# First norm on token rows, one step for group A's meta queries, and all low parts of the output units on VectorE

### What does this kernel compute?

```python
meta = jnp.broadcast_to(meta_tokens[None], (B, 16, 1024))
h_res = jnp.concatenate([meta, x], axis=1)            # 16 + 256 tokens
for l in range(2):
    h = rmsnorm(h_res, g_mix[l])
    qa, ka, va, qb, kb, vb, uc = jnp.split(h @ w_in[l], splits, axis=-1)
    qa, ka, qb, kb = per-head rmsnorm of each
    o_a = sliding_window_attention(qa, ka, va, sinks[l], table_a)   # A: 8 heads, 2 of keys
    o_b = diff_attention(qb, kb, vb, table_b, lam, g_out[l], ...)   # B: 4 heads, 2 softmaxes each
    o_c = multiscale_pool(uc, w_pool[l], pool_scale[l])             # C: windows 2, 4, 8, 16
    h_res = h_res + jnp.concatenate([o_a, o_b, o_c], -1) @ w_out[l]
    h = rmsnorm(h_res, g_ffn[l])
    h_res = h_res + (swiglu if l == 0 else moe_swiglu)(h, ...)
return h_res[:, 16:]
```

### Which lines change?

The first norm of layer 0 is computed on token rows (squares summed along the free axis, two token tiles and the meta tokens), and the scaled rows are transposed; the plain transposes into X move between the first projections. GpSimd rounds the first unit. Constants and parameters that are needed later are loaded behind the first weight chunk. Query tiles are taken in the opposite order; group A's meta queries of layer 0 are one unit of all eight heads. Keys are doubled (`kd`) after `qb1` rather than after all projections. ScalarE rounds four output units during the last projections and four in steps 1, 3, 5, 7; VectorE makes all eight low parts, four before the first step and four in steps 2, 4, 6, 8; GpSimd has the pooled channels alone. Probabilities are copied with one instruction where two stood.

```diff
 def query_tiles(l):
-    return [META, REAL0, REAL1] if l < DEPTH - 1 else [REAL0, REAL1]
+    return [REAL1, REAL0, META] if l < DEPTH - 1 else [REAL1, REAL0]
 ...
+            for h in ([ALL] if (g, qt) == ("A", META) else range(n))]
 # first_products, TensorE
                 for k in range(KT):
+                    if norm_no == 0 and k + AHEAD < KT:
+                        turn_scaled(k + AHEAD)
 # projections, TensorE
                     project(l, name)
+                    if l == 0 and name in BESIDE:      # qa2, qa3, ka0, va0
+                        turn_two(2 * BESIDE.index(name))
 ...
+                    if l == 0 and name == "qa1":
+                        distances()
                     waiting = name if normed(name) or name in VALUES else None
+                    if name == KEYS_DOUBLED:           # qb1
+                        drained(pe, ("z", l, "ka0"))
+                        for i in range(2):
+                            key = ("kd", l, i)
 ...
 # scores_of, TensorE
+                if h == ALL:
+                    for j in range(A_HEADS // 2):
+                        cols = o[:, 2 * N_META * j:2 * N_META * (j + 1)].rearrange("p (i k) -> p i k", i=2)
+                        kv = j // 2
+                        ins = pe.matmul(cols, q_a[:, j, t0:t1], k_pad[:, 2 * kv:2 * kv + 2, k0:k1], ...)
 # values_of, TensorE
+                if h == ALL:
+                    drained(pe, ("vrep",))
+                    close(pe.matmul(ob[:, 0:A_HEADS * HD], probs_t[:, n % 2, 0:P], v_heads, ...), okey)
 # ScalarE, first_norm and steps
+                nc.scalar.activation(unit_rows[:, 0, :], x_rows[:, 0, :], ACT.Square,
+                                     accum_out=row_sum[:, 0:1]).then_inc(rows_summed, 1)
 ...
+                    if name in ("vb1", "uc0"):
+                        for i in range(2):
+                            round_out_unit(l, i + 2 * (name == "uc0"))
 ...
-                    if n in range(1, 2 * SLOTS + 1):
-                        m = OUT_UNITS[l][n - 1]
-                        act.wait_ge(ring_full[(m // 2) % TRUNK_RING], 16 * (m // 2 // TRUNK_RING + 1))
-                        nc.scalar.copy(out_unit(l, n - 1)[0], trunk_weights(m)).then_inc(unit_rounded, 1)
+                    if n % 2 and n // 2 < SLOTS:
+                        round_out_unit(l, SLOTS + n // 2)
 # VectorE
+            def split_out_unit(l, i):
+                n = OUT_UNITS[l][i]
+                hi, lo = out_unit(l, i)
+                dve.wait_ge(unit_rounded, n + 1)
+                V.tensor_tensor(lo, trunk_weights(n), hi.bitcast(F32), ALU.subtract).then_inc(unit_split, 1)
 ...
+            def first_norm():
+                V.tensor_tensor_reduce(unit_rows[0:N_META, 2, :], x_meta[0:N_META, :], ..., row_sum[0:N_META, 2:3])
 ...
+                    V.tensor_scalar(unit_rows[:, 0, cols], x_rows[:, 0, cols], row_std[:, 0:1], None, ALU.mult)
 ...
+                dve.wait_ge(unit_split, OUT_UNITS[l][0])
+                for i in range(SLOTS):
+                    split_out_unit(l, i)
 ...
+                    if n and n % 2 == 0 and n // 2 <= SLOTS:
+                        split_out_unit(l, SLOTS + n // 2 - 1)
 # GpSimd
+            pool.wait_ge(ring_full[0], 16)
+            G.tensor_copy(t_hi[:, 0, :], trunk_weights(0)).then_inc(unit_rounded, 1)
             split_unit(0)
 ...
-                out_units(l, range(SLOTS))
 ...
-                out_units(l, range(SLOTS, 2 * SLOTS))
```

More of the change, by code:

```diff
@@ L136, in bias_column @@
     return TOKENS[REAL1][0] - TOKENS[qt][0]
+ALL = "all"
 def units(l):
-    return [(g, qt, h) for g, n in (("A", A_HEADS), ("B", B_HEADS)) for qt in query_tiles(l) for h in range(n)]
+    return [(g, qt, h) for g, n in (("A", A_HEADS), ("B", B_HEADS)) for qt in query_tiles(l)
+            for h in ([ALL] if (g, qt) == ("A", META) else range(n))]
 LAG = 3
 PROJECTIONS = ["qa0", "qa1", "qa2", "qa3", "ka0", "va0", "qb0", "qb1", "kb0", "kb1", "vb0", "vb1", "uc0", "uc1"]
+AHEAD = 3
+BESIDE = ["qa2", "qa3", "ka0", "va0"]
+KEYS_DOUBLED = "qb1"
 CHUNK_ENDS = ["qa1", "qa3", "va0", "qb1", "kb1", "vb1", "uc1"]
@@ L238, in add @@
     def add(key):
-        held = key[0] in ("o", "ms")
+        held = key[0] in ("o", "ms", "xt", "dist", "kd") or key == ("z", 0, "qa0")
         b = 6 + turn[1] % 2 if held else turn[0] % 6
@@ L243, in add @@
         of[key] = (b, used[b])
-    for k in range(KT):
-        add(("xt", k))
-    add(("dist",))
+    for k in range(AHEAD):
+        add(("xs", k))
     for l in range(DEPTH):
-        add(("ms", l, 0))
+        if l:
+            add(("ms", l, 0))
         waiting = None
@@ L252, in plan_banks @@
             add(("z", l, name))
+            if l == 0 and name == PROJECTIONS[0]:
+                for k in range(AHEAD, KT):
+                    add(("xs", k))
+            if l == 0 and name in BESIDE:
+                for k in range(2):
+                    add(("xt", 2 * BESIDE.index(name) + k))
+            if l == 0 and name == "qa1":
+                add(("dist",))
             if waiting:
@@ L266, in plan_banks @@
                 add(("pt", l, o))
-            if v and v[2] == 0:
+            if v and v[2] in (0, ALL):
                 add(("o", l, v[:2]))
@@ L556, in build @@
         bias_loaded = sem("bias_loaded")
+        gains_loaded = sem("gains_loaded")
+        meta_summed = sem("meta_summed")
+        meta_std = sem("meta_std")
+        meta_inverse = sem("meta_inverse")
+        rows_summed = sem("rows_summed")
+        rows_std = sem("rows_std")
+        rows_inverse = sem("rows_inverse")
+        meta_scaled = sem("meta_scaled")
+        rows_scaled = [sem(f"rows_scaled{t}") for t in range(2)]
         squared = sem("squared")
@@ L569, in build @@
         sink_exp = sem("sink_exp")
+        meta_low = sem("meta_low")
+        meta_total = sem("meta_total")
         probs_mixed = sem("probs_mixed")
@@ L846, in _, with turn_tokens, turn_scaled, turn_two @@
             ident = const("ident")
-            pe.wait_ge(x_loaded, 32)
-            pe.wait_ge(consts_loaded, 16)
-            for k in range(KT):
-                key = ("xt", k)
-                o = open_job(key)
[L853 to L867, removed]
+            def turn_tokens(o, meta, rows, k):
+                cols = slice(k * P, (k + 1) * P)
+                pe.transpose(o[:, 0:16], meta[0:N_META, cols], ident[0:N_META, 0:N_META])
+                pe.transpose(o[:, 16:144], rows[:, 0, cols], ident)
+                return pe.transpose(o[:, 144:272], rows[:, 1, cols], ident)
+            def turn_scaled(k):
+                half = k // (KT // 2)
+                pe.wait_ge(meta_scaled, half + 1)
+                for t in range(2):
+                    pe.wait_ge(rows_scaled[t], half + 1)
+                close(turn_tokens(open_job(("xs", k)), unit_rows[:, 2, :], unit_rows[:, 0:2, :], k), ("xs", k))
+            pe.wait_ge(consts_loaded, 16)
+            for k in range(AHEAD):
+                turn_scaled(k)
+            def turn_two(first):
+                pe.wait_ge(meta_loaded, 16)
+                pe.wait_ge(x_loaded, 16)
+                for k in (first, first + 1):
+                    close(turn_tokens(open_job(("xt", k)), x_meta, x_rows, k), ("xt", k))
+            def distances():
+                pe.wait_ge(dist_loaded, 48)
+                key = ("dist",)
+                o = open_job(key)
+                close(pe.matmul(o[0:N_BIAS, 0:N_DIST], tab[0:N_BUCKETS, :], hot[0:N_BUCKETS, :], start=True,
+                                stop=True), key)
             def project(l, name):
@@ L907, in scores_of @@
                 k0, k1 = TOKENS[kts[0]][0], TOKENS[kts[-1]][1]
+                if h == ALL:
+                    key = ("s", l, u, 0)
+                    o = open_job(key)
+                    for j in range(A_HEADS // 2):
+                        cols = o[:, 2 * N_META * j:2 * N_META * (j + 1)].rearrange("p (i k) -> p i k", i=2)
+                        kv = j // 2
+                        ins = pe.matmul(cols, q_a[:, j, t0:t1], k_pad[:, 2 * kv:2 * kv + 2, k0:k1], start=True, stop=True)
+                    close(ins, key)
+                    return
                 for i in range(1 + (g == "B")):
@@ L944, in values_of @@
                 ob = ps[bank_of[okey][0]]
-                if h == 0:
+                if h in (0, ALL):
                     open_job(okey)
                 drained(pe, ("pt", l, u))
+                if h == ALL:
+                    drained(pe, ("vrep",))
+                    close(pe.matmul(ob[:, 0:A_HEADS * HD], probs_t[:, n % 2, 0:P], v_heads, start=True, stop=True), okey)
+                    return
                 vcol = HD * (h // 4) if g == "A" else 2 * HD + B_V * h
@@ L975, in _ @@
                     project(l, name)
+                    if l == 0 and name in BESIDE:
+                        turn_two(2 * BESIDE.index(name))
+                    if l == 0 and name == "qa1":
+                        pe.wait_ge(all_consts_loaded, 16)
```

(133 more changed lines are left out.)

99 lines of the change are left out of this document (56 added, 43 removed).

### What did one profiled run look like?

One profiled execution on the slowest core, in us unless ns is written; L12 is line 12 of the kernel. 1 busy time (PEld: TensorE's weight loads), 2 busy tenths in 40 slices (PEclk: granted clock), 3 DMA queues, 4 the chain that ended last, 5 costly groups with the idle time before them and its releaser, 6 DMA issues.

```text
span 1498.3 us, 22841 instructions
## 1 busy us (share of the span) xinstructions
PE 1436.6 (96%) x7760; PEld 1230.8 (82%) x7760; DVE 1188.3 (79%) x1500; ACT 1015.1 (68%) x1347; POOL 107.1 (7%) x106
## 2 busy tenths in 40 slices
PE   6989899999888899999999999999999999999998
PEld 5878799999877788888878878878878887887886
DVE  5767555544757599999889989899988898998898
ACT  4465444433564487777877777878778878777875
POOL 0470000000153010000000000000000000000010
PEclk8989999999999999999999999999999999999999
DMA  9800596455310599999999999999999999999980
GB/s 324 199 1 2 211 371 191 158 180 178 123 66 1 195 401 393 393 397 394 393 389 396 375 357 393 364 363 392 375 361 376 388 366 368 386 372 357 395 313 30
DMA packets 207464, 437.75 MB, mean 292 GB/s; under 512 B 7016, under 2 KB 55316, under 8 KB 207400
## 3 DMA queue, kind: packets, MB, share of 16 engines
q1 hardware_dynamic: 200688, 412.18, 76.0%
q0 software_dynamic: 6160, 23.26, 4.4%
q10 hardware_dynamic: 552, 1.47, 0.3%
HBM read 420.54 MB, written 16.34 MB: 292 GB/s over the span
## 4 chain that ended last, share of the span: by engine, by line
PE 64%; DVE 3%; issue 2%; ACT 1%; DVEq 0%; ACTq 0%
PE bank L1190 14%; PE bank L1188 14%; PE bank L1189 13%; PE bank L1215 6%; PE bank L1217 6%; PE bank L1216 6%; PE bank L1200 1%; ACT w_hi L1469 1%; DVE te_lo L1842 0%; PE bank L1156 0%; PE bank L1002 0%; PE bank L1005 0%; PE bank L1004 0%; DVE w_lo L1799 0%; DVE hid_lo L1914 0%
## 5 line engine op out<-in xcount | busy, mean ns | idle before, releaser
L1799 DVE TENSOR_TENSOR w_lo<-ring,w_hi 128x1024 fp32r<-128x1024 f32 x672 | 798.6, 1221 | 96.0 <-ACT w_hi L1469 81.7
L1469 ACT CAST w_hi<-ring 128x1024 fp32r<-128x1024 f32 x672 | 699.7, 1053 | 172.9 <-PE bank L1190 95.0
L1188 PE MATMUL bank<-w_hi,te_hi 128*128 128x512 f32 x896 | 353.5, 395 | 1.5 <-DVE te_lo L1842 1.2
L1190 PE MATMUL bank<-w_hi,te_lo 128*128 128x512 f32 x896 | 350.0, 391 | 0.0
L1189 PE MATMUL bank<-w_lo,te_hi 128*128 128x512 f32 x896 | 349.0, 390 | 0.0
L1188 PEld LDWEIGHTS bank<-w_hi,te_hi 128*128 128x128 f32 x896 | 168.3, 188 | 35.8 <-DVE te_lo L1842 1.4
L1190 PEld LDWEIGHTS bank<-w_hi,te_lo 128*128 128x128 f32 x896 | 168.2, 188 | 35.8
L1189 PEld LDWEIGHTS bank<-w_lo,te_hi 128*128 128x128 f32 x896 | 168.4, 188 | 34.2
L1215 PE MATMUL bank<-w_hi,hid_hi 128*128 128x512 f32 x448 | 179.2, 400 | 2.3 <-DVE hid_lo L1914 2.3
L1563 DVE TENSOR_TENSOR t_lo<-ring,t_hi 128x1024 fp32r<-128x1024 f32 (+1 forms) x87 | 102.9, 1199 | 98.1 <-ACT t_hi L1294 98.1
L1217 PE MATMUL bank<-w_hi,hid_lo 128*128 128x512 f32 x448 | 176.9, 395 | 0.0
(11 more groups left out here) (234 smaller groups left out, 1751.3 us busy)
## 6 DMA issues: line engine op xcount, KB each, us to landing
ring<-in_w_exp_gate SPq DMA_DIRECT2D x112, 1024.0 KB, 7.5
ring<-in_w_exp_up SPq DMA_DIRECT2D x112, 1024.0 KB, 7.9
ring<-in_w_exp_down SPq DMA_DIRECT2D x112, 1024.0 KB, 7.4
ring<-in_w_in SPq DMA_DIRECT2D x14, 1024.0 KB, 8.4
ring<-in_w_ffn_gate SPq DMA_DIRECT2D x11, 1024.0 KB, 11.9
ring<-in_w_ffn_up SPq DMA_DIRECT2D x11, 1024.0 KB, 11.1
x_scratch<-work POOLq DMA_DIRECT2D x2, 4352.0 KB, 27.5
ring<-in_w_out SPq DMA_DIRECT2D x8, 1024.0 KB, 5.1
```

The lines of the kernel that those rows point to most:

```text
L1188: pe.matmul(o[:, :], te_hi[:, k, :], hi[:, cols], start=k == 0, stop=False)
L1190: ins = pe.matmul(o[:, :], te_lo[:, k, :], hi[:, cols], start=False, stop=k == KT - 1)
L1469: nc.scalar.copy(w_hi[:, n % SLOTS, :], unit_weights(n)).then_inc(unit_rounded, 1)
L1799: V.tensor_tensor(w_lo[:, n % SLOTS, :], unit_weights(n), w_hi[:, n % SLOTS, :].bitcast(F32), ALU.subtract).then_inc(unit_split, 1)
```

### How long did it take before?

| | |
|---|---|
| median of 3 runs (lowest to highest) | 1500.31 us (1499.92 to 1501.85) |
| profiled execution, its span | 1499.87 us, 1498.3 us |
| TensorE, VectorE, ScalarE, GpSimd busy | 96%, 79%, 68%, 7% |
| low part of a unit on VectorE (L1563), on GpSimd (L1993) | 1.2 us, 2.36 us |
| rounding of a unit on ScalarE (L1294, L1410) | 1.03 us |
| three transposes of one token block (L854 to L856), at 15 us | 0.44 us |
| TensorE's wait for k_pad at the first score of each layer | 1.4 us |

### Faster or slower?

New time over old: 0.9935, so faster.

The changed kernel takes 1491.72 us (median of 4 runs, 1489.30 to 1492.17), beside 1501.01 us before: a ratio of 0.9935, interval 0.9918 to 0.9952, 9.3 us faster. The predicted time was 1486 us.

The account below looks back on a forecast made before the run. TensorE, busy 96% of the span, with a full expert stage behind both layers, was taken as the bound, so savings shift the end equally. Terms 2 + 6 + 1 + 7 - 2 = 14 us gave 1486 us, range 1478 to 1494.

Parts of the forecast that it names:

- The start: Start of layer 0: first product near 16 us, eight earlier, of which 2 us are kept after transposes move into projections.
- The meta queries and the earlier keys: Group A's meta queries as one step, keys doubled earlier in each layer: 6 us saved together, 1 more in layer 1.
- GpSimd's low parts: Both layers: VectorE no longer held up beside GpSimd's low parts; excesses of 7.5 and about 6 us, some 7 us saved.
- VectorE's eight low parts per layer: Before attention and in group A's steps: 1.2 us each, mostly hidden by idle time and TensorE's work; minus 2 us in all.

### Why the direction and the range held, and which step failed

The main cause of the 9.3 us lies in layer 0: an earlier start and a shorter attention. By its first feed-forward product the changed kernel is 9.4 us ahead (161.52 against 170.89 us), 5.7 us of it by the first score; layer 1 and what follows give 1.7 us of that back in the profiled executions. With group A's meta queries as eight units again the kernel took 1497.83 us instead of 1491.72 us, 6.1 us, and with the old start alone put back 1494.20 us, 2.5 us. The keys doubled earlier account for some 2.6 us, read from traces and not run by itself: from the first input product to the first score, layer 0 takes 55.1 us with the old start where it took 56.5 us before, and layer 1 takes 53.1 us instead of 54.2 us; TensorE's wait of 1.35 us for the padded keys at the first score is gone in both layers. The low parts moved from GpSimd to VectorE gave nothing: with all of them back on GpSimd the kernel took 1489.84 us, not above the changed kernel.

- **The start was to keep 2 us of eight: right, and a little low.** The first product came 9.85 us earlier, at 14.21 us, and GpSimd's low part of the first unit was what it waited for last; GpSimd's rounding of that unit took 1.04 us, where the prediction allowed up to 2.34 us. From there to the first score the changed kernel takes 60.7 us, and the one with the old start 55.1 us: the plain transposes and the copies into X had moved into the projections. So 3.8 us were left at the first score of layer 0 (74.94 against 78.72 us with the old start). The way from there to 2.5 us lies in layer 1: group A's steps took 26.1 us there and, with the old start, 24.1 us, though the two kernels do not differ in these steps.
- **The meta queries and the earlier keys were to give 7 us: somewhat low.** They gave 6.1 us and about 2.6 us. The meta term is uncertain by some microseconds, since the kernel with eight units again ran between 1492 and 1500 us, and a second fall of TensorE's clock is part of it. The two terms leave out a price that the prediction had at nothing: four low parts, the preparation of the one step and the terms of group B's mixing weight stand ahead of VectorE's first score in layer 0, and TensorE's wait for the first exponential grew from 0.34 to 2.65 us; the kernel with eight units has them too.
- **GpSimd's low parts were to give back 7 us by no longer holding up VectorE: right, and that the size came out so well is partly luck.** In layer 1 the longest mixing instruction of group B's two softmaxes fell from 2.41 us to 0.50 us, and what follows group A's steps is 5.5 us shorter than with the low parts on GpSimd (59.5 against 65.0). In layer 0 no mixing instruction was held; in group A's steps two instructions of 128x8 took 2.13 and 1.60 us with the low parts on GpSimd and 0.15 and 0.17 us as changed. The prediction put the excess in layer 0 at about 6 us; four instructions of 128x8 before (1.73, 0.42, 0.62 and 2.08 us, against 0.15 to 0.17 us) give 4.2 us. Between the kernel with all low parts on GpSimd and the one with the four in the steps cut to 8 columns on VectorE lie 7.2 us (1489.84 and 1482.67 us): that is what the low parts on GpSimd cost.
- **VectorE's eight low parts per layer were to cost 2 us in all, since TensorE's own work and ScalarE's fewer roundings hide most of them: this step failed.** With the four low parts of group A's steps cut to 8 of 1024 columns, the kernel took 1482.67 us, 9.0 us less. The prediction counted what VectorE adds (4.9 us a layer) against TensorE's work, as if the two overlapped freely. But VectorE's instructions run in order: the next score and the copy of the probabilities stand behind each low part, and TensorE idled up to 2.4 us for that copy. In layer 1, with half of 6 us idle, TensorE then ran 15 us at a mean clock of 0.54, where the clock stayed at 1.00 before and with the short low parts. There the consequence is larger than the delay: four low parts are 4.9 us of VectorE, and group A's steps grew by 7.0 us over those with short ones (26.1 against 19.1), by 5.0 us in the run with the old start (24.1). In layer 0 they grew by 3.9 us (27.9 against 24.0), and the clock fell there with the short low parts too.

With the measured terms the sum is 2.5 + 6.1 + 2.6 + 7.2 - 9.0 = 9.4 us, beside 9.3 us measured. The separate terms come from different runs and traces, and the longer wait ahead of layer 0's attention is in none of them, so that they agree so closely is luck.

Why did the four low parts in group A's steps of layer 1 cost so little on GpSimd? VectorE's scores and copies there read their data from PSUM (`bank` in the rows), where TensorE's products land, and the scores have one full operand, the bias, in SBUF, where the kernel keeps its other tiles; with the low parts back on GpSimd, no VectorE instruction in these steps reached 1 us, and the steps took 16.6 us. In group B the mixing reads both operands from SBUF, and it was those instructions that took up to 2.5 us. The Trainium skill, "SBUF — State Buffer", section "Who interferes with whom", says that a VectorE instruction with two SBUF inputs contends with a GpSimd instruction that reads SBUF, and that one with at most one SBUF input does not, outside VectorE's 2-port modes. The traces agree, in both directions: VectorE's low part, with two SBUF inputs, stretched a GpSimd instruction from 0.76 us to 1.71 us. So in layer 1 the change took the low parts from an engine that was nearly harmless in group A's steps and harmful in group B's. In layer 0 GpSimd was harmful in group A's steps as well, since the held 128x8 instructions, which read both operands from SBUF, fell beside its low parts there.

What stays open: how much of the slower steps is the clock and how much the delay itself, as no run changed one without the other; what the earlier keys are worth by themselves; and what the order of the query tiles does in layer 0. In layer 1 the new order does not slow group A's steps: with the low parts on GpSimd they took 16.6 us, and 17.8 us before.

### What carries over to other kernels?

Work that is moved to an engine with idle time is paid for by what stands behind it in that engine's queue, not by the engine's busy share: look at which instruction another engine waits for next, and keep long instructions out of steps where TensorE waits for a short copy. A second engine's interference is likewise read instruction by instruction: here the same GpSimd work left a score with a PSUM operand at 0.48 us, and held those with two SBUF operands up by as much as 2 us. When an experiment adds or removes PSUM jobs, compare the waits of stages that the edit does not touch: with the old start put back, a shifted rotation of banks brought a wait of 6.2 us and made the kernel 5.8 us slower (1500.01 against 1494.20 us with the rotation set right), which first looked like the effect under test.

### What was not expected of the hardware?

TensorE's clock fell though no single wait in layer 1's group A steps was longer than 2.4 us: TensorE had been busy 3.02 of the 6 us from 424 to 430 us, and the clock was at 0.50 from 432 us. It was back at 1.00 only in the window from 445 us, though by the records TensorE was busy 13.52 of the 15 us between. How long it stays low varies: in the kernel with the old start, with the same steps, it fell at 433 us and was back at 1.00 from 441 us. The Trainium skill, "TensorE: Matmul & The Clock Gate", section "What's actually happening", says that a monitor of recent activity sets this clock; the windows of layer 1 agree, with 0.54 behind the gaps and 1.00 with the low parts cut short, where the longest wait at this place was 1.35 us.
